# Mixing rounds of a two-block kernel: where the exponential's table is loaded, and three steps in another order

## The chip, the cores and the metric

The kernel runs on one core of a Trainium2 chip. The metric is the device time of one launch in microseconds (us), median of several runs; lower is better. Five engines work side by side, each with its own queue of instructions, and wait for one another by semaphores: TensorE (PE; its weight loads are PEld), VectorE (DVE), ScalarE (ACT), GpSimd (POOL), and SyncE (SP), which here issues nearly all transfers.

## The reference

Two transformer-like blocks on 512 tokens of width 1024, all in float32. The change touches only the first half of the first block, with 16 meta tokens put in front (528 columns):

```
h   = rms_norm(x) @ w_in            # b, c, h, q, k, v, two gates
y   = b * causal_dwconv(c * h)      # three taps, per channel
z   = q k^T / 8                     # per head, 16 heads of 64
log_fail = log_sigmoid(z) - z, only where s < t     # = -softplus(z)
survive  = sum of log_fail over s < j < t
A   = exp(log_sigmoid(z) + survive), only where s < t
o   = A v
out = (sigmoid(g1) * (y @ w1) + sigmoid(g2) * (o @ w2)) @ w_out
```

Softplus is computed as max(z, 0) + ln(1 + exp(-|z|)), so each head takes an absolute value, an exponential, a logarithm, and later a second exponential for A.

## The kernel before, in words

Every product of activations and weights is made from split numbers: a value is stored as a high half (rounded to the format of the fast matmul) and a low half (value minus high), and three products high x high, high x low, low x high are added up. A weight row of 128 x 1024 comes by one transfer into `WR` (two buffers), ACT copies it to `WH` (`split_hi`, L1403), DVE subtracts to get `WL` (`split_lo`, L1874), and PE may use it. SP issues the transfer of row n once `split_lo` of row n-2 has freed the buffer. Jobs' results lie in two PSUM tiles `J`, used in turn; a reader that is done raises `read_out`.

The mixing stage has eight rounds (m = 0 to 7; round 0 and the last stand alone in the program, the six between are passes of a loop). A round makes, for 128 channels, b, c, h, q, k and v, the convolution `CV` and its product with b in `CT` (stored as `YH`, `YL`), and two heads, the even one (2m) and the odd one (2m+1). The order on each engine is written out by hand and is the same in each round; a round's rows are counted from n = 2 + 8m, its uses of `J` from t = 10m.

For a head, PE makes `scores` into `Z`. ACT's `softplus` takes absolute value (L1473), exponential (L1475) and logarithm (L1477) in `E`; DVE finishes it (L1953); POOL's five selects mask the diagonal blocks (L2520). `fail_hi` on ACT (`LH` L1484, `GH` L1486) and `fail_lo` on DVE (`LATER`, `LL`, `GL`) split the result, and PE's `accumulate` adds the sums to `Z`. ACT's `weight_exp` (L1492) takes the exponential of `Z`, POOL masks it again, `weight_hi` (`AH`, L1499) and `weight_lo` (`AL`) split it, PE's `values` multiplies with v, and `head_out` writes the head's result: high half `OH` on ACT (L1506), low half `OL` on DVE. `OL` is the last reader of that `J` tile, so PE's job n+7 waits for it.

The second half of a round runs so on the three engines (even head's weights, odd head's softplus):

- ACT: splits n+6, n+7, n+8, `weight_exp`, `weight_hi`, split n+9, `YH`, `softplus` of the odd head, `head_out`, `fail_hi`, `q_hi` (`QS`, the next round's q), split n+10, `k_hi_` (`KS`, the next round's k, four copies). The odd head's `weight_exp` and `weight_hi` stand at the top of the next round, around split n+3 of that round.
- DVE: the three taps of `CV` (L2049, L2051), split n+8, `weight_lo`, `CT`, split n+9, `softplus`, `YL`, `head_out`, `fail_lo`, `q_lo` (`QS`, L1934), split n+10, `k_lo` (`KL`, twice).
- PE: `accumulate` even, job n+5, `scores` odd, `values` even, job n+6, job n+7, `accumulate` odd, then the next round's job n, which waits for `KL`.

Behind round 7 come the gates (L1555 on): their first pass takes, on ACT, a sigmoid, a split, a sigmoid, a split, then the last head's `weight_exp`. The kernel's text loads no function tables; the compiler adds the instructions for it, ACT_TABLE_LOAD. In the mixing rounds of the trace one stands ahead of each logarithm (L1477) and one ahead of each `weight_exp` (L1492), 16 each; softplus's own exponential (L1475) has one only in its first use, and absolute values and copies have none there.

Of the kernel before, what the change touches and what calls it, by code (L numbers as in the profile page):

```python
# [18 lines left out]
ACT = mybir.ActivationFunctionType  # L19
AX = mybir.AxisListType  # L20

P = 128
# [133 lines left out]
def val(x):  # L156

    return as_lin(x).value
# [57 lines left out]
def build(nc, weights, cond, params, tokens, bmat, cmat, positions, out):  # L216
    ctx = ExitStack()
    with ctx:
# [6 lines left out]
        def sb(name, shape, offset, dt=F32):  # L225
            return nc.alloc_sbuf_tensor_at(name, shape, dt, offset=BASE + offset)
# [45 lines left out]
        M2 = M1 + 16928  # L272
        IDENT = sb("IDENT", [P, P], M2)
        ONES = sb("ONES", [P, P], M2 + 512)
# [3 lines left out]
        CR = sb("CR", [P, 16], M2 + 3072)  # L278
        CHL = sb("CHL", [P, DT, 2], M2 + 3136, F32R)
        MST = sb("MST", [48, P], M2 + 1024)  # L280
        NP = params.shape[1]
        RSTD = sb("RSTD", [P, 8], M2 + 3200)
        PRM = sb("PRM", [P, NP], M2 + 3360)
# [1111 lines left out]
        def _(act):  # L1395
            def split_hi(n):
                n = as_lin(n)
                if n.base >= N_LAST:
                    return
                act.wait_ge(w_landed[n % RAW], val(16 * (n // RAW) + 16))  # L1400
                if positive(n - SPLIT + 1):
                    act.wait_ge(job_done, val(n - SPLIT + 1))
                act.activation(WH[:, n % SPLIT, :], WR[:, n % RAW, :], ACT.Copy).then_inc(w_hi, 1)  # L1403
# [75 lines left out]
            def fail_hi(h):  # L1479
                h = as_lin(h)  # L1480
                act.wait_ge(lf_masked, val(len(DIAGONAL) * (h + 1)))
                if positive(h):
                    act.wait_ge(cum_done, val(h))
                act.activation(LH[:], E[:], ACT.Copy).then_inc(lf_hi, 1)  # L1484
                act.wait_ge(later_step, val(3 * h + 3))
                act.activation(GH[:], LATER[:], ACT.Copy).then_inc(later_hi, 1)  # L1486
# [14 lines left out]
            def head_out(h, m, t):  # L1501

                h = as_lin(h)
                r = slice(64 * (h % 2), 64 * (h % 2) + 64)
                act.wait_ge(pv_done, val(h + 1))
                act.activation(OH[r, cols(m * L1 + LIVE, KEPT)], JO[as_lin(t) % 2][r], ACT.Copy).then_inc(o_hi, 1)  # L1506

            def mix(m, last=False):
                n, t, h = N_MIX + 2 + 8 * m, T_MIX + 10 * m, 2 * m
                later = m.base or m.reg is not None  # L1510
                if later:
                    weight_exp(h - 1)
                split_hi(n + 3)
                if later:
                    weight_hi(h - 1)
                src = job_result(t + 4, n)
                if positive(m):
                    act.wait_ge(vt_done, val(m))
                act.activation(halves(VT[:]), src, ACT.Copy).then_inc(read_out[(t + 4) % 2], 1)
                split_hi(n + 4)  # L1520
                softplus(h)
                if later:
                    head_out(h - 1, m - 1, t + 5)
                fail_hi(h)
                job_result(t + 6, n + 1)
                if positive(m):
                    act.wait_ge(y_lo, val(m))
                act.activation(halves(CT[:, 0:KEPT]), JK[(t + 6) % 2], ACT.Copy).then_inc(read_out[(t + 6) % 2], 1)
                split_hi(n + 5)
                act.wait_ge(vt_done, val(m + 1))  # L1530
                if positive(h):
                    act.wait_ge(pv_done, val(h))
                act.activation(VH[:, 0:4 * P], J[(t + 7) % 2][:, 0:4 * P], ACT.Copy)
                act.activation(VH[0:META, 4 * P:], J[(t + 7) % 2][0:META, 4 * P:5 * P], ACT.Copy).then_inc(v_hi, 1)
                split_hi(n + 6)
                split_hi(n + 7)
                split_hi(n + 8)
                weight_exp(h)
                weight_hi(h)
                split_hi(n + 9)  # L1540

                act.wait_ge(read_out[slot(t + 9)], nth(t + 9) + 1)
                act.activation(YH[:, cols(m * L1 + LIVE, KEPT)], CT[:, 0:KEPT], ACT.Copy).then_inc(y_hi, 1)
                softplus(h + 1)
                head_out(h, m, t + 10)
                fail_hi(h + 1)
                if not last:
                    q_hi(m + 1, t + 11, n + 6)
                    split_hi(n + 10)
                    k_hi_(t + 12, n + 7)  # L1550
# [34 lines left out]
            for m in range(DT):  # L1585
                n, t = N_OUT + 2 * m, T_OUT + m
# [51 lines left out]
            n = N_DOWN + SPLIT - 1  # L1638
            for m in range(DT):
                t = T_DOWN + m  # L1640
# [217 lines left out]
            for m in range(DT):  # L1858
                n, t = N_OUT2 + m, T_OUT2 + m
# [8 lines left out]
        def _(dve):  # L1868
            def split_lo(n):
                n = as_lin(n)  # L1870
                if n.base >= N_LAST:
                    return
                dve.wait_ge(w_hi, val(n + 2))
                dve.tensor_tensor(WL[:, n % SPLIT, :], WR[:, n % RAW, :], WH[:, n % SPLIT, :].bitcast(F32),  # L1874
                                  ALU.subtract).then_inc(w_lo, 1)
# [73 lines left out]
            def softplus(h):  # L1949

                h = as_lin(h)
                dve.wait_ge(soft_step, val(3 * h + 3))
                dve.scalar_tensor_tensor(out=E[:], in0=ZS, scalar=0.0, in1=E[:],  # L1953
                                         op0=ALU.max, op1=ALU.add).then_inc(sp_ready, 1)
# [30 lines left out]
            def head_out(h, m, t):  # L1985
                h, t = as_lin(h), as_lin(t)
                r = slice(64 * (h % 2), 64 * (h % 2) + 64)
                dve.wait_ge(o_hi, val(h + 1))
                low(OL[r, cols(m * L1 + LIVE, KEPT)], JO[t % 2][r], OH[r, cols(m * L1 + LIVE, KEPT)])\
                    .then_inc(read_out[t % 2], 1)  # L1990

            def mix(m, last=False):
                n, t, h = N_MIX + 2 + 8 * m, T_MIX + 10 * m, 2 * m
                later = m.base or m.reg is not None
                dve.nop().then_inc(read_out[(t + 3) % 2], 1)
                split_lo(n + 3)
                if later:
                    weight_lo(h - 1)
                split_lo(n + 4)
                softplus(h)  # L2000
                if later:
                    head_out(h - 1, m - 1, t + 5)
                else:
                    dve.nop().then_inc(read_out[(t + 5) % 2], 1)
                fail_lo(h)
                split_lo(n + 5)
                dve.wait_ge(v_hi, val(m + 1))
                low(VL[:, 0:4 * P], J[(t + 7) % 2][:, 0:4 * P], VH[:, 0:4 * P])
                low(VL[0:META, 4 * P:], J[(t + 7) % 2][0:META, 4 * P:5 * P], VH[0:META, 4 * P:])\
                    .then_inc(read_out[(t + 7) % 2], 1)  # L2010
                split_lo(n + 6)
                split_lo(n + 7)
                dve.wait_ge(job_done, val(n + 4))
                if positive(m):
                    dve.wait_ge(mod_saved, val(16 * m))
                dve.tensor_copy(MROW[0:2, 0:2 * P], ZT[0:2, 0:2 * P]).then_inc(mod_rows, 1)

                dve.wait_ge(job_done, val(n + 5))
                dve.wait_ge(read_out[slot(t + 6)], nth(t + 6) + 1)
                dve.tensor_tensor(halves(PP[:, 2:2 + KEPT]), JK[(t + 8) % 2], halves(CT[:, 0:KEPT]), ALU.mult)\  # L2020
                   .then_inc(read_out[(t + 8) % 2], 1)
                dve.wait_ge(read_out[slot(t + 8)], nth(t + 8) + 1)
                if later:
                    dve.wait_ge(read_out[slot(t + 9 - 10)], nth(t + 9 - 10) + 1)
                taps(m, cw_mix, DT, conv_step, KEPT)
                split_lo(n + 8)
                weight_lo(h)
                dve.wait_ge(job_done, val(n + 6))
                dve.tensor_tensor(halves(CT[:, 0:KEPT]), JK[(t + 9) % 2], halves(CV[:, 0:KEPT]), ALU.mult)\
                   .then_inc(read_out[(t + 9) % 2], 1)  # L2030
                split_lo(n + 9)
                softplus(h + 1)
                dve.wait_ge(y_hi, val(m + 1))
                low(YL[:, cols(m * L1 + LIVE, KEPT)], CT[:, 0:KEPT], YH[:, cols(m * L1 + LIVE, KEPT)]).then_inc(y_lo, 1)
                head_out(h, m, t + 10)
                fail_lo(h + 1)
                if not last:
                    q_lo(m + 1, t + 11)
                    split_lo(n + 10)
                    k_lo(m + 1, t + 12)  # L2040
# [786 lines left out]
```

## Time and profile before

| what | value |
|---|---|
| median of three runs | 1852.38 us (1851.7 to 1852.97) |
| profiled execution | 1852.97 us, span 1851.2 us |
| PE busy over the span | 1757.1 us, 95% |
| DVE, ACT, POOL busy | 55%, 48%, 19% |
| eight mixing rounds | about 60 to 511 us of the span |

A busy engine in such a table is a mean over many stages; what a stage waits for is read from the stage. All times of events are counted in us from the start of the span. In a timeline a row is one instruction, or several of a kind merged; in brackets stands how long its engine was idle before it, and what ended that.

### The profile page before, as it was taken

The page shows a single profiled execution, that of the slowest core. Times are in us where ns is not written, and L with a number is a line of the kernel's source. Part 1 is how long each engine was busy: PE and PEld are TensorE (multiplying, and loading weights), DVE is VectorE, ACT ScalarE, POOL GpSimd, SP SyncE. Part 2 cuts the span into 40 slices and gives each one's busy share as a digit, 9 for nine tenths or more (in the row PEclk, how much of TensorE's full clock was granted, in tenths as well). Part 3 has the DMA queues.
Part 4 walks back from the last instruction along what each step waited for, and adds up shares of the span by engine and source line. Part 5 has one row for each costly group of instructions (what it writes and reads, how often), then busy time and mean ns, then how long its engine had stood idle before and what let it go on. Part 6 is the DMA issues. An engine that isn't in the chain of part 4 may idle for free.

```text
span 1851.2 us, 30779 instructions
## 1 busy us (share of the span) xinstructions
PE 1757.1 (95%) x11685; PEld 1574.6 (85%) x11685; DVE 1023.7 (55%) x1538; ACT 897.6 (48%) x1213; POOL 359.6 (19%) x520
## 2 busy tenths in 40 slices
PE   5899999999999999999999999999999999999996
PEld 5899999999999998899998888778877777788885
DVE  3455665655633336787565234477577777754443
ACT  3576666666633334333333222367565565633332
POOL 0011101111100003498880784000000000000001
PEclk9999999999999999799999997999999999999998
DMA  3222223222222235244333443665221221233332
GB/s 119 69 68 81 75 72 91 79 65 72 81 80 91 91 124 185 49 145 133 100 130 101 137 135 104 238 171 169 74 74 52 80 74 51 79 103 121 123 97 102
DMA packets 68034, 189.11 MB, mean 102 GB/s; under 512 B 15284, under 2 KB 19572, under 8 KB 67832
## 3 DMA queue, kind: packets, MB, share of 16 engines
q1 hardware_dynamic: 64040, 176.04, 30.2%
q0 software_dynamic: 3920, 12.06, 2.4%
q8 instruction: 49, 0.80, 0.2%
q14 instruction: 25, 0.20, 0.0%
HBM read 165.76 MB, written 19.95 MB: 100 GB/s over the span
## 4 chain that ended last, share of the span: by engine, by line
PE 70%; DVE 9%; ACT 9%; issue 6%; DMA 3%; POOL 1%; SPq 1%; ACTq 0%; DVEq 0%
PE J L870 25%; PE J L1139 17%; PE J L886 7%; PE J L1108 6%; DMA WR<-weights 3%; PE Z L926 2%; PE J L1274 2%; PE J L1264 2%; PE J L1319 2%; DVE WL L1874 2%; POOL E L2520 1%; DVE MX L2396 1%; ACT E L1477 1%; ACT E L1473 1%; PE Z L948 1%
## 5 line engine op out<-in xcount | busy, mean ns | idle before, releaser
L1874 DVE TENSOR_TENSOR WL<-WR,WH 128x1024 fp32r<-128x1024 f32 x271 | 356.3, 1316 | 310.8 <-ACT WH L1403 302.6
L1403 ACT ACTIVATE WH<-WR 128x1024 fp32r<-128x1024 f32 x271 | 285.3, 1054 | 241.7 <-DMA WR<-weights 118.6
L870 PE MATMUL J<-XH,WH 128*128 128x258 f32 (+1 forms) x1376 | 285.6, 289 | 30.8 <-issue 11.0
L870 PE MATMUL J<-XH,WL 128*128 128x258 f32 (+1 forms) x1376 | 281.8, 287 | 0.0
L870 PE MATMUL J<-XL,WH 128*128 128x258 f32 (+1 forms) x1376 | 275.7, 285 | 0.0
L870 PEld LDWEIGHTS J<-XH,WH 128*128 128x128 f32 x1376 | 219.6, 193 | 37.6 <-issue 26.3
L870 PEld LDWEIGHTS J<-XH,WL 128*128 128x128 f32 x1376 | 217.2, 193 | 0.0
L870 PEld LDWEIGHTS J<-XL,WH 128*128 128x128 f32 x1376 | 213.9, 191 | 0.1
L2520 POOL TENSOR_SCALAR_AFFINE_SELECT E<-E 128x128 f32<-128x128 f32 (+2 forms) x160 | 52.2, 364 | 449.3 <-DVE E L1953 239.1
L2538 POOL TENSOR_TENSOR SA<-SQ 128x512 f32<-128x512 f32 (+1 forms) x3 | 3.9, 1314 | 682.0 <-ACT SQ L1659 492.4
L1139 PE MATMUL J<-X2H,WH 128*128 128x512 f32 x168 | 68.8, 410 | 1.7 <-ACT X2H L1671 1.7
L886 PE MATMUL J<-XH,WL 128*128 128x512 f32 x176 | 69.2, 393 | 0.0
L886 PE MATMUL J<-XH,WH 128*128 128x512 f32 x176 | 69.2, 393 | 0.0
L1108 PE MATMUL J<-FH,WH 128*128 128x512 f32 x176 | 68.6, 390 | 0.0
L1108 PE MATMUL J<-FH,WL 128*128 128x512 f32 x176 | 68.5, 389 | 0.0
L1108 PE MATMUL J<-FL,WH 128*128 128x512 f32 x176 | 68.5, 389 | 0.0
L886 PE MATMUL J<-XL,WH 128*128 128x512 f32 x176 | 68.3, 395 | 0.0
L2051 DVE SCALAR_TENSOR_TENSOR CV<-PP,PRM,CV 128x512 f32<-128x512 f32 (+1 forms) x60 | 63.2, 1054 | 8.0 <-DVE CV L2049 1.2
L926 PE MATMUL Z<-ONES,SQ 128*128 128x1 f32 (+2 forms) x316 | 50.1, 292 | 18.5 <-ACT SQ L1409 15.9
L1139 PE MATMUL J<-X2H,WL 128*128 128x512 f32 x168 | 67.1, 399 | 0.0
L926 PEld LDWEIGHTS Z<-ONES,SQ 128*128 128x128 f32 (+2 forms) x316 | 49.9, 269 | 19.5 <-issue 10.6
L1953 DVE SCALAR_TENSOR_TENSOR E<-Z,E 128x1348 f32<-128x1348 f32 x16 | 25.0, 1562 | 73.8 <-ACT E L1477 73.8
(432 smaller groups left out, 4162.9 us busy)
## 6 DMA issues: line engine op xcount, KB each, us to landing
WR<-weights SPq DMA_DIRECT2D x271, 512.0 KB, 3.6
CPS<-cp_dram SPq DMA_DIRECT2D x8, 576.0 KB, 6.0
cp_dram<-CQR POOLq DMA_DIRECT2D x16, 144.0 KB, 2.8
cp_dram<-CQI POOLq DMA_DIRECT2D x16, 144.0 KB, 2.8
X<-tokens SPq DMA_DIRECT2D x4, 528.0 KB, 5.3
H<-tokens SPq DMA_DIRECT2D x8, 264.0 KB, 3.8
bp_dram<-BQR POOLq DMA_DIRECT2D x8, 256.0 KB, 2.3
bp_dram<-BQI POOLq DMA_DIRECT2D x8, 256.0 KB, 3.1
```

What stands on the lines that cost most here:

```text
L870: mm = pe.matmul(o[:, 512 * h:512 * h + half], ws[:, s, w], xs[:, a:a + half], start=(k == 0 and i == 0 and part != WITH_LOW), stop=(k == ...
L886: mm = pe.matmul(J[t % 2][:, 0:SEQ], ws[:, n % SPLIT, w], xs[:, k * L1 + META:(k + 1) * L1], start=(k == 0 and i == 0 and part != WITH_LOW ...
L926: mm = pe.matmul(ZC[0:w, b:b + 1], src[:, b * w:(b + 1) * w], ONES[:, 0:1], start=first and b == 0, stop=last, skip_group_check=True)
L1108: mm = pe.matmul(J[t % 2][:, 0:SEQ], ws[:, n % SPLIT, w], xs[:, k * SEQ:(k + 1) * SEQ], start=(k == 0 and i == 0), stop=(k == FT - 1 and i ...
L1139: mm = pe.matmul(o[:, 0:S2], ws[:, s, w], xs[:, k * S2:(k + 1) * S2], start=(k == 0 and i == 0 and part != WITH_LOW), stop=(k == 7 and i = ...
L1264: mm = pe.matmul(o, ws[:, (n + 1 + 2 * j) % SPLIT, w], xs[:, k * S2:(k + 1) * S2], start=(k == 0 and i == 0), stop=(k == 7 and i == 2))
L1274: mm = pe.matmul(J[turn % 2][:, 0:S2], ws[:, s, w], xs[:, k * S2:(k + 1) * S2], start=(k == 0 and i == 0), stop=(k == LATT - 1 and i == 2))
L1319: mm = pe.matmul(J[(t + 6 + x) % 2][:, P * j:S2], vs[:, P * j:P * (j + 1)], ps[:, j, P * j:], start=(j == 0 and a == 0), stop=(j == 3 and ...
L1403: act.activation(WH[:, n % SPLIT, :], WR[:, n % RAW, :], ACT.Copy).then_inc(w_hi, 1)
L1874: dve.tensor_tensor(WL[:, n % SPLIT, :], WR[:, n % RAW, :], WH[:, n % SPLIT, :].bitcast(F32), ALU.subtract).then_inc(w_lo, 1)
L2051: dve.scalar_tensor_tensor(out=cv, in0=src, scalar=tap, in1=cv, op0=ALU.mult, op1=ALU.add).then_inc(step, 1)
L2520: pool.affine_select(out=d, in_=d, compare_op=ALU.is_gt, fill=0.0, base=base, pattern=[[1, w]], channel_multiplier=-1).then_inc(done, 1)
```

## The change

A tile `EXP1` of one column is added. `load_exp` on ACT takes the exponential of one column of ones into it; nobody reads it. It is called in each round behind each head's `softplus` and the `head_out` that follows. On DVE, the odd head's `head_out` (`OL`) is put ahead of `YL`. On both engines split n+9 moves from behind `weight_hi` (ACT) and behind `CT` (DVE) to behind the odd head's `fail_hi` and `fail_lo`.

```
--- before.py
+++ after.py
@@ -278,6 +278,7 @@
         CR = sb("CR", [P, 16], M2 + 3072)
         CHL = sb("CHL", [P, DT, 2], M2 + 3136, F32R)
         MST = sb("MST", [48, P], M2 + 1024)
+        EXP1 = sb("EXP1", [P, 1], M2 + 3232)
         NP = params.shape[1]
         RSTD = sb("RSTD", [P, 8], M2 + 3200)
         PRM = sb("PRM", [P, NP], M2 + 3360)
@@ -1505,6 +1506,10 @@
                 act.wait_ge(pv_done, val(h + 1))
                 act.activation(OH[r, cols(m * L1 + LIVE, KEPT)], JO[as_lin(t) % 2][r], ACT.Copy).then_inc(o_hi, 1)
 
+            def load_exp():
+
+                act.activation(EXP1[:], ONES[:, 0:1], ACT.Exp)
+
             def mix(m, last=False):
                 n, t, h = N_MIX + 2 + 8 * m, T_MIX + 10 * m, 2 * m
                 later = m.base or m.reg is not None
@@ -1521,6 +1526,7 @@
                 softplus(h)
                 if later:
                     head_out(h - 1, m - 1, t + 5)
+                load_exp()
                 fail_hi(h)
                 job_result(t + 6, n + 1)
                 if positive(m):
@@ -1537,13 +1543,13 @@
                 split_hi(n + 8)
                 weight_exp(h)
                 weight_hi(h)
-                split_hi(n + 9)
-
                 act.wait_ge(read_out[slot(t + 9)], nth(t + 9) + 1)
                 act.activation(YH[:, cols(m * L1 + LIVE, KEPT)], CT[:, 0:KEPT], ACT.Copy).then_inc(y_hi, 1)
                 softplus(h + 1)
                 head_out(h, m, t + 10)
+                load_exp()
                 fail_hi(h + 1)
+                split_hi(n + 9)
                 if not last:
                     q_hi(m + 1, t + 11, n + 6)
                     split_hi(n + 10)
@@ -2028,12 +2034,12 @@
                 dve.wait_ge(job_done, val(n + 6))
                 dve.tensor_tensor(halves(CT[:, 0:KEPT]), JK[(t + 9) % 2], halves(CV[:, 0:KEPT]), ALU.mult)\
                    .then_inc(read_out[(t + 9) % 2], 1)
-                split_lo(n + 9)
                 softplus(h + 1)
+                head_out(h, m, t + 10)
                 dve.wait_ge(y_hi, val(m + 1))
                 low(YL[:, cols(m * L1 + LIVE, KEPT)], CT[:, 0:KEPT], YH[:, cols(m * L1 + LIVE, KEPT)]).then_inc(y_lo, 1)
-                head_out(h, m, t + 10)
                 fail_lo(h + 1)
+                split_lo(n + 9)
                 if not last:
                     q_lo(m + 1, t + 11)
                     split_lo(n + 10)
```

## Rows read from the trace of the kernel before

**Rows 1.** The page's chain that ended last: shares of the span by engine.

```profile
PE 70%; DVE 9%; ACT 9%; issue 6%; DMA 3%; POOL 1%; SPq 1%; ACTq 0%; DVEq 0%
```

**Rows 2.** Waits of PE, 60 to 520: us in total, times, longest us.

```profile
PE J L1009 <- DVE AL L1878: 6.5, 8, 1.1
PE J L870 <- DVE KL L1878: 6.0, 7, 1.0
PE J L870 <- DVE OL L1878: 5.5, 6, 1.4
```

**Rows 3.** Timeline of ACT, round 3: start us, us, instruction, idle before and releaser.

```profile
241.17 1.33 ACT L1484 ACTIVATE LH<-E 128x1348 fp32r<-128x1348 f32 x1 [2.25 <-POOL E L2520]
...
252.59 1.06 ACT L1403 ACTIVATE WH<-WR 128x1024 fp32r<-128x1024 f32 x1 [1.44 <-DMA WR<-weights]
253.66 1.28 ACT L1492 ACT_TABLE_LOAD   x1
254.96 1.30 ACT L1492 ACTIVATE E<-Z 128x1348 f32<-128x1348 f32 x1
...
270.99 1.33 ACT L1484 ACTIVATE LH<-E 128x1348 fp32r<-128x1348 f32 x1 [2.79 <-POOL E L2520]
...
276.80 0.61 ACT L1458 ACTIVATE KS<-J 64x528 fp32r<-64x528 f32 x1 [1.52 <-PE J L870]
```

**Rows 4.** Timeline of DVE, same round.

```profile
255.06 0.75 DVE L2051 SCALAR_TENSOR_TENSOR CV<-PP,PRM,CV 128x516 f32<-128x516 f32 x1 [0.16 <-DVE CV L2051]
255.94 1.22 DVE L1874 TENSOR_TENSOR WL<-WR,WH 128x1024 fp32r<-128x1024 f32 x1
...
269.24 0.69 DVE L1878 TENSOR_TENSOR YL<-CT,YH 128x516 f32 x1
269.84 0.68 DVE L1878 TENSOR_TENSOR OL<-J,OH 64x516 f32 x1
...
274.94 1.40 DVE L1934 SCALAR_TENSOR_TENSOR QS<-J,QS 64x516 fp32r<-64x516 f32 x2
276.37 1.23 DVE L1874 TENSOR_TENSOR WL<-WR,WH 128x1024 fp32r<-128x1024 f32 x1
...
279.30 0.71 DVE L1878 TENSOR_TENSOR KL<-J,KS 64x528 fp32r<-64x528 f32 x1 [0.55 <-ACT KS L1461]
```

**Rows 5.** Timeline of POOL, same round: five selects each.

```profile
239.96 1.18 POOL L2520 TENSOR_SCALAR_AFFINE_SELECT E<-E 128x116 f32<-128x116 f32 x5 [10.98 <-DVE E L1953]
256.32 1.88 POOL L2520 TENSOR_SCALAR_AFFINE_SELECT E<-E 128x116 f32<-128x116 f32 x5 [15.19 <-ACT E L1492]
```

**Rows 6.** Groups of ACT by line, 60 to 700: xcount, busy us, mean ns.

```profile
L1403 ACT ACT_TABLE_LOAD x7 | 9.0, 1283 | 0.1
...
L1593 ACT ACTIVATE SM<-PRM 128x32 f32<-128x32 f32 x1 | 0.2, 231 | 0.0
```

**Rows 7.** Timeline of ACT behind round 7.

```profile
498.77 1.05 ACT L1403 ACTIVATE WH<-WR 128x1024 fp32r<-128x1024 f32 x1
...
501.13 1.30 ACT L1492 ACTIVATE E<-Z 128x1348 f32<-128x1348 f32 x1
```

**Rows 8.** Timeline of DVE in round 7.

```profile
495.38 1.07 DVE L1878 TENSOR_TENSOR GL<-LATER,GH 128x416 fp32r<-128x416 f32 x2
```

**Rows 9.** DMA issues, 484 to 510: KB each, median us from issue to landing.

```profile
WR<-weights SPq DMA_DIRECT2D x4, 512.0 KB, 3.5
```

**Rows 10.** Windows: us; busy PE, PEld, DVE, ACT, POOL; granted clock; DMA share, GB/s.

```profile
151.00:153.00 2.00, 2.00 (x9) 1.99 (x9) 1.37 (x2) 1.63 (x2) 0.00 (x0) 0.58 0.00 0
...
429.00:431.00 2.00, 2.00 (x11) 2.00 (x11) 0.00 (x0) 1.98 (x2) 0.00 (x0) 0.50 0.83 233
...
232.10:287.10 55.00, 51.85 (x414) 49.97 (x414) 32.19 (x45) 37.22 (x40) 6.82 (x20) 1.00 0.26 76
```

**Rows 11.** Chain of waits, 60 to 560: start us, us, what.

```profile
97.05 2.58 PE J L1009 x18
...
150.78 4.17 PE J L1009 x18
```

More of the change, by code:

```diff
@@ L280, in build @@
         MST = sb("MST", [48, P], M2 + 1024)
+        EXP1 = sb("EXP1", [P, 1], M2 + 3232)
         NP = params.shape[1]
@@ L1506, in head_out, with load_exp @@
                 act.activation(OH[r, cols(m * L1 + LIVE, KEPT)], JO[as_lin(t) % 2][r], ACT.Copy).then_inc(o_hi, 1)
+            def load_exp():
+                act.activation(EXP1[:], ONES[:, 0:1], ACT.Exp)
             def mix(m, last=False):
@@ L1523, in mix @@
                     head_out(h - 1, m - 1, t + 5)
+                load_exp()
                 fail_hi(h)
@@ L1539, in mix @@
                 weight_hi(h)
-                split_hi(n + 9)
                 act.wait_ge(read_out[slot(t + 9)], nth(t + 9) + 1)
@@ L1545, in mix @@
                 head_out(h, m, t + 10)
+                load_exp()
                 fail_hi(h + 1)
+                split_hi(n + 9)
                 if not last:
@@ L2030, in mix @@
                    .then_inc(read_out[(t + 9) % 2], 1)
-                split_lo(n + 9)
                 softplus(h + 1)
+                head_out(h, m, t + 10)
                 dve.wait_ge(y_hi, val(m + 1))
                 low(YL[:, cols(m * L1 + LIVE, KEPT)], CT[:, 0:KEPT], YH[:, cols(m * L1 + LIVE, KEPT)]).then_inc(y_lo, 1)
-                head_out(h, m, t + 10)
                 fail_lo(h + 1)
+                split_lo(n + 9)
                 if not last:
```

## The prediction

> **What bounds the kernel now.** I read the chain of waits first: TensorE (PE) holds 70% of it, so only time in which PE stands still can be won [rows 1]. The waits of PE over the eight mixing rounds come next: values waiting for `AL` 6.5 us, a job waiting for `KL` 6.0, a job waiting for `OL` 5.5 [rows 2]. All three lie in the second half of a round, from the even head's `weight_exp` to the end of `k_lo`. The third view, the timelines of round 3 by engine, shows this half as one chain over ScalarE (ACT), VectorE (DVE) and GpSimd (POOL) with PE waiting beside it: split n+8 at 252.59, which a weight transfer released, the table load at 253.66, the exponential at 254.96 [rows 3], its masks [rows 5], `AH`, `AL`, `CT`, `YH`, the odd head's softplus and masks, `LH` at 270.99 [rows 3], and the low halves up to `KL` at 279.30 [rows 4]. The first half hangs on PE's first job and its scores; the change leaves its order as it is.
>
> **Part by part, rounds 1 to 6.**
> *The load at the weights.* The even head's exponential starts 254.96 - 253.66 = 1.30 earlier [rows 3]: scores and split are there by then. The odd head's load goes too, but within a round PE does not wait for those weights.
>
> *The masks behind it.* They would start at 256.32 - 1.30 = 255.02. Five undisturbed selects take 1.18 in all, some 0.24 apart. The five that met the split's subtraction (255.94 to 257.16) took 1.88 and ended at 258.20 [rows 4, 5]: four of them, 0.25 each, came after 257.2, so one was held until the subtraction was over. An earlier start puts four selects before 255.94 and leaves the fifth to wait: the masks end at 257.22, and 0.98 of the 1.30 remains. A tap, at 255.06 to 255.81 [rows 4], lies across them too, and no row has a tap beside a select: held by it as well, they end at 257.40, and 0.80 remains. I take 0.9, in the middle, and keep both ends.
> A rule of the Trainium skill speaks for the lower end: "SBUF — State Buffer", section "Who interferes with whom", says that a vector operation with both inputs in SBUF shuts out a GpSimd operation that reads SBUF until it is over. The subtraction's row agrees; the tap has two such inputs too. By the rule six rounds gain 0.6 us less than my value gives; if it does not hold for the tap, 0.5 more.
>
> *Values.* `AL` comes 0.9 earlier, so PE's wait for it, at most 1.1 [rows 2], falls to 0.1 or 0.2.
>
> *Head's low half first.* `OL` takes the place of `YL`: 269.84 - 269.24 = 0.60 on top of 0.9 [rows 4]. PE's next job can start 1.5 earlier, and its wait for `OL`, 0.9 in these rounds, falls to about 0.4. `YL` comes 0.6 later than it would; the next round's `CT` and the gates are the first to ask for it, much later: nothing.
>
> *The new load and exponential.* 1.28 [rows 3] and for one column about 0.23, the price of the nearest row, 32 columns [rows 6] (between 0.1 and 0.23 it makes no difference here): 1.5. They stand where ACT idles, 2.25 before the even head's `LH` and 2.79 before the odd head's [rows 3]. Hidden, with 0.7 to spare. If masks came so early that this cover was gone, what is missing would go straight into the round.
>
> *Split n+9 moved.* Neither of its old places is a link of the chain above, so leaving them brings nothing. In the new place ACT spends 1.05 between `GH` and `QS`, inside the 1.52 for which it waits before `KS` [rows 3]; `KS` starts when PE is done, about 1.4 earlier. DVE has no such room. `QS` could start at 274.94 - 0.9 = 274.04; now the split comes first (1.2), then `QS` 1.43, split n+10 1.2, two `KL` of 0.65 and 0.71: 279.23, against 279.30 + 0.71 = 280.01 [rows 4]. So 0.78 arrives at PE, and its wait for `KL` grows from 0.95 to about 1.6, because PE itself is done some 1.45 earlier. The transfer that split n+9 releases (load n+11) is issued 12 us later, at 275.3, and lands 3.5 later [rows 9], at 278.8; ACT asks for it after its next exponential, at 279.2: nothing. SP's queue has nothing else due behind it.
>
> Six rounds: 6 x 0.78 = **-4.7 us** (from -3.6 with 0.60 each, to -7.8 if all 1.30 came through).
>
> **Round 0** gains nothing: the eight waits for `AL` [rows 2] are those of rounds 1 to 7 and of the last head. It pays the split in DVE's tail: **+0.2** (0 to 0.3).
>
> **Round 7 and the way out.** Behind it come the gates, where ACT has a split (row n+5 of the gates) ahead of the last head's `weight_exp`; now it stands at 498.77, and that exponential at 501.13 [rows 7]. Its transfer goes into the buffer that split n+9 frees. The DVE half of split n+9 stood long before, ahead of softplus; now it follows `GL`, which ends at 495.38 + 1.07 [rows 8], about 496.5, and would end at 495.9 (0.6 earlier, a middle value between 0 and 0.98). Split until 497.1, issue 0.1, landing 3.5 [rows 9]: 500.75 instead of 498.77. Split 1.05, load 1.28 (the sigmoid has changed the table, so this load stays), exponential at 503.1: **+2.0** (1.6 to 2.6). PE, earlier by 1.2, then waits some 3.5 us for the last `AL`.
>
> **The clock.** Right behind PE's wait for `AL` the granted clock fell to about half in rounds 1 and 6 (0.58 and 0.50 of full speed, the lower of its two levels, 1.2 GHz), while round 3 kept 1.00 over all its waits [rows 10]. The values took 4.17 instead of 2.58 [rows 11]: 1.6 each. With that wait nearly gone I let both falls go. But rounds 1 and 6 had no wait for `OL` (six waits, none in 0, 1 and 6 [rows 2]), 0.9 each, which comes back: 3.2 - 1.8 = **-1.4** (0 to -3.2). The 3.5 us of idle before the last values should bring one fall: **+1.6** (0 to 3.2).
>
> **Sum:** -4.7 + 0.2 + 2.0 - 1.4 + 1.6 = -2.3 us. The profiled execution took 1852.97 (span 1851.2), the highest of the three runs and 0.6 over their median of 1852.38. So **1850.7 us**, 0.1% under the median. What the measurement can tell from no change I put at 0.2%, 3.7 us: below 1848.7 is faster, above 1856.1 slower.
>
> **The rivals.**
> 1. *No fall of the clock anywhere.* For it: round 3 passed three waits of about 1 us without one. Against: the last wait is 3.5. Then -4.7 + 0.2 + 2.0 - 1.4 = -3.9, and down to 1847 if the tap does not hold the masks and both falls had cost their full price: about 1848.5, faster. Chance 0.22.
> 2. *The clock falls behind the longer wait for `KL` in one to three rounds.* PE's idle there grows from 0.95 to 1.6; the falls of now came behind idle of about 1. Against: behind `KL` none came yet, and dense work follows it. Each costs 1.6, since the next round's first half hangs on PE: 1852.3 to 1855.5. Chance 0.17.
> 3. *The same in four rounds or more: slower.* The place is the first job of rounds 1 to 7, the price 1.6 a fall, and it decides from the fourth on: 1850.7 + 4 x 1.6 = 1857.1, with six 1860.3. Chance 0.07.
> 4. *The load stays at the weights all the same*, as one stands at the head of seven passes of the gates, ahead of a mere copy [rows 6]. At the head of a round's pass it would cost nothing (odd head); if it stayed at the even head, the gain of 0.9 is gone, `KL` comes 0.2 later in eight rounds, and the way out is 2.6 late with its fall: 1852.97 + 1.6 + 2.6 + 1.6 = 1858.8, slower. Chance 0.04.
>
> The forecast itself: 0.50.
>
> **How the numbers follow.** The forecast's own range is 1849 to 1852; rival 1 reaches to 1847, rival 2 to 1855.5. Range 1847.2 to 1855.6, which leaves out rivals 3 and 4 and the lowest of 1. Faster: rival 1 and a little of the forecast, 0.23. Slower: 3 and 4, 0.11. Same: 0.66.
>
> **What would show it.** No load ahead of the even head's exponential, one behind each `OH`; the even head's masks ending with the split's subtraction; PE's wait for `AL` near 0.1, for `OL` 0.4, for `KL` 1.6; rounds 1 to 6 each 0.8 shorter; on the way out, ACT waiting for a weight transfer and PE idle over 3 us before the last values. The prediction is wrong if `KL` is not late (then a round gains 1.3), if the way out shows no wait for a transfer, or if the clock falls behind `KL` in many rounds.

## The result and the profile after

The changed kernel takes **1857.72 us** (median of 10 runs, 1854.77 to 1864.36) against 1850.85 for the kernel before in the same sessions (median of 10, 1847.99 to 1853.93): ratio **1.0038**, 95% interval 1.0025 to 1.005. It is slower by 7 us, where 1850.7 was forecast and 1855.6 was the upper end of the range. The profiled execution took 1859.61, its span is 1857.8; against the 1851.2 of before that is 6.6 more.

The page's chain that ended last, shares of the span by engine (after):

```profile
PE 65%; DVE 11%; ACT 9%; issue 8%; DMA 4%; POOL 3%; SPq 1%; ACTq 0%; DVEq 0%
```

Beside [rows 1] PE has given up 5 points; DVE, POOL, DMA and issue took them. Work that stood beside PE has become the chain. Where PE stands still, 60 to 520 (after; us in total, times, longest us):

```profile
PE J L871 <- DVE KL L1884: 13.6, 7, 2.2
PE J L1010 <- DVE AL L1884: 6.1, 8, 3.6
...
PE J L871 <- DVE OL L1884: 3.0, 7, 1.4
```

Beside [rows 2]: the wait for `OL` is 0.26 or 0.27 in the rounds, where it was 0.7 to 0.9, and the last head's is 1.4 as before. The wait for `AL` shrank to 0.2 to 0.6 in the rounds and is 3.6 on the way out. The wait for `KL` rose from 6.0 to 13.6, 7.6 more: what the first two gave in the rounds, some 6.3 together, the third took. Round 3, ACT, DVE and POOL in turn (after; start us, us, instruction, idle before and releaser):

```profile
254.15 1.07 ACT L1404 ACTIVATE WH<-WR 128x1024 fp32r<-128x1024 f32 x1 [1.76 <-DMA WR<-weights]
255.12 1.28 ACT L1493 ACTIVATE E<-Z 128x1348 f32<-128x1348 f32 x1
...
269.10 1.28 ACT L1511 ACT_TABLE_LOAD   x1
270.39 0.20 ACT L1511 ACTIVATE EXP<-ONES 128x1 f32<-128x1 f32 x1
272.32 1.33 ACT L1485 ACTIVATE LH<-E 128x1348 fp32r<-128x1348 f32 x1 [1.73 <-POOL E L2526]
...
277.57 0.61 ACT L1459 ACTIVATE KS<-J 64x528 fp32r<-64x528 f32 x1
```

```profile
256.31 0.75 DVE L2057 SCALAR_TENSOR_TENSOR CV<-PP,PRM,CV 128x516 f32<-128x516 f32 x1 [0.16 <-DVE CV L2057]
257.18 1.34 DVE L1880 TENSOR_TENSOR WL<-WR,WH 128x1024 fp32r<-128x1024 f32 x1
...
270.11 0.68 DVE L1884 TENSOR_TENSOR OL<-J,OH 64x516 f32 x1
270.71 0.78 DVE L1884 TENSOR_TENSOR YL<-CT,YH 128x516 f32 x1
...
276.15 1.22 DVE L1880 TENSOR_TENSOR WL<-WR,WH 128x1024 fp32r<-128x1024 f32 x1
277.40 1.40 DVE L1940 SCALAR_TENSOR_TENSOR QS<-J,QS 64x516 fp32r<-64x516 f32 x2
278.83 1.23 DVE L1880 TENSOR_TENSOR WL<-WR,WH 128x1024 fp32r<-128x1024 f32 x1
280.09 1.42 DVE L1884 TENSOR_TENSOR KL<-J,KS 64x528 fp32r<-64x528 f32 x2
```

```profile
256.46 2.60 POOL L2526 TENSOR_SCALAR_AFFINE_SELECT E<-E 128x116 f32<-128x116 f32 x5 [14.01 <-ACT E L1493]
270.26 2.03 POOL L2526 TENSOR_SCALAR_AFFINE_SELECT E<-E 128x116 f32<-128x116 f32 x5 [11.19 <-DVE E L1959]
```

To compare rounds, count from the start of the even head's absolute value (before, then after), and set the odd head's masks of before beside them:

```profile
232.99 1.30 ACT L1473 ACTIVATE E<-Z 128x1348 f32<-128x1348 f32 x1 [0.17 <-PE Z L971]
234.32 1.30 ACT L1474 ACTIVATE E<-Z 128x1348 f32<-128x1348 f32 x1 [0.17 <-PE Z L972]
269.39 1.57 POOL L2520 TENSOR_SCALAR_AFFINE_SELECT E<-E 128x116 f32<-128x116 f32 x5 [11.19 <-DVE E L1953]
```

The load no longer stands ahead of the exponential, which starts 20.80 in instead of 21.97, 1.17 earlier. Its masks take 2.60 where they took 1.88 [rows 5] and end 24.74 in instead of 25.21: only 0.47 is left. The odd head's masks take 2.03, and in the kernel before, where `YL` stood ahead of `OL`, the same round's took the 1.57 above (e1 below keeps that order and shows 1.56). There the 0.47 ends: `LH` starts 38.00 in, before (270.99) and after. And DVE's tail, from `GL` to `KL` without a pause, holds one split more: `KL` ends 47.19 in instead of 47.02.

**The clock.** The first job behind `KL` in three neighbouring rounds (after; chain of waits, 60 to 560), then windows behind the same three waits (columns as in [rows 10]: the granted clock is the third number from the end):

```profile
170.03 7.53 PE J L871 x48
...
226.50 6.05 PE J L871 x48
...
281.87 7.54 PE J L871 x48
```

```profile
170.60:174.00 3.40, 3.40 (x18) 3.40 (x17) 1.87 (x2) 1.33 (x1) 1.17 (x1) 0.51 0.51 152
226.50:229.90 3.40, 3.40 (x28) 3.40 (x29) 1.23 (x1) 1.94 (x2) 1.93 (x5) 1.00 0.45 145
283.30:286.70 3.40, 3.40 (x18) 3.40 (x17) 1.94 (x2) 0.75 (x1) 0.00 (x0) 0.50 0.39 141
```

In four of the seven rounds that begin behind a wait for `KL` the granted clock falls to half, 1.2 GHz, as PE starts again or up to 1.4 us into the job, and the job takes 7.5 instead of 6.05. The waits ahead of the three jobs shown were 2.20, 1.97 and 2.12. In the kernel before these waits were 0.62 to 0.95 and no fall stood behind one.

**The way out** (after, ACT behind round 7, then the window of the last head's values):

```profile
504.93 1.06 ACT L1404 ACTIVATE WH<-WR 128x1024 fp32r<-128x1024 f32 x1 [2.04 <-DMA WR<-weights]
506.01 1.28 ACT L1493 ACT_TABLE_LOAD   x1
507.30 1.30 ACT L1493 ACTIVATE E<-Z 128x1348 f32<-128x1348 f32 x1
```

```profile
512.10:518.90 6.80, 4.74 (x18) 4.66 (x18) 2.99 (x4) 0.64 (x2) 0.00 (x0) 0.50 0.23 80
```

The split waits for its transfer, the exponential is late, PE is idle for 3.63 before the last values, and all of these then run at half clock.

**Where the 6.6 us are.** By the starts of the even heads: round 0, 55.40 to 55.90, +0.5. Rounds 1 to 6, 332.55 to 336.10, +3.5: rounds with the clock at full were 55.0 to 55.2 before and are 54.9 to 55.0 now, so their shape brought some -0.7 in six; four with a fall take 56.3 to 56.9, +6.3 over the others, where two falls before had cost +2.1. From round 7's start to the head's own job on the way out, 55.63 (to 510.80) and 60.21 (to 519.10), +4.6. The remaining -2.0 lies before and behind that stretch, in code that is unchanged; why is open.

### The profile page after: what moved, and what is told of

Its sections match the earlier page's. It is cut to its first block, busy times and chain, and to the rows that moved or that the text cites. A ratio compares the mean times of both kernels' runs of the same rounds, so it can differ in the third digit from the quotient of the medians.

```text
span 1857.8 us, 30796 instructions
## 1 busy us (share of the span) xinstructions
PE 1760.4 (95%) x11685; PEld 1577.6 (85%) x11685; DVE 1024.6 (55%) x1538; ACT 901.1 (49%) x1230; POOL 367.8 (20%) x520
## 4 chain that ended last, share of the span: by engine, by line
PE 65%; DVE 11%; ACT 9%; issue 8%; DMA 4%; POOL 3%; SPq 1%; ACTq 0%; DVEq 0%
PE J L871 21%; PE J L1140 17%; PE J L887 7%; PE J L1109 6%; DMA WR<-weights 3%; POOL E L2526 3%; PE Z L927 2%; PE J L1275 2%; PE J L1265 2%; DVE WL L1880 2%; PE J L1320 2%; DVE E L1959 1%; ACT E L1478 1%; ACT LH L1485 1%; ACT E L1474 1%
## 5 line engine op out<-in xcount | busy, mean ns | idle before, releaser
L2526 POOL TENSOR_SCALAR_AFFINE_SELECT E<-E 128x128 f32<-128x128 f32 (+2 forms) x160 | 61.4, 420 | 446.4 <-DVE E L1959 259.4
```

The source lines that it names most:

```text
L2526: pool.affine_select(out=d, in_=d, compare_op=ALU.is_gt, fill=0.0, base=base, pattern=[[1, w]], channel_multiplier=-1).then_inc(done, 1)
```

## The experiments

In all ratios the kernel before, timed in the same sessions, is the divisor; its medians there were 1849.43 to 1850.85.

**The three parts, each alone and two together.** *e1_load_only* has the change's `load_exp` and nothing else:

```
                 softplus(h)
+                load_exp()                 # and behind head_out of the odd head
                 fail_hi(h)
```

> Only load_exp, the order and split n+9 as before. Theory (masks): the even head's exponential starts 1.2 to 1.3 us earlier, but its masks meet a tap and the split's subtraction and take 2.6 instead of 1.8, so AL comes only 0.5 earlier; masks of the odd head 1.57 as before; PE waits for AL 0.45, for OL 0.85, for KL 0.95; rounds 1 to 6 each 0.45 shorter, way out as before, no fall of the clock behind KL: about 3 us faster than before, ratio 0.9985. Rival (clock alone; the chain itself gains 0.8 a round): masks end 0.9 earlier, rounds 0.8 shorter, ratio 0.997. Rival (the new exponential costs): LH later, ratio over 1.

Measured: 1843.52 us, ratio **0.9969** (0.9957 to 0.998). Its even and odd masks in round 3, and PE's waits:

```profile
254.58 2.61 POOL L2527 TENSOR_SCALAR_AFFINE_SELECT E<-E 128x116 f32<-128x116 f32 x5 [13.81 <-ACT E L1493]
268.38 1.56 POOL L2527 TENSOR_SCALAR_AFFINE_SELECT E<-E 128x116 f32<-128x116 f32 x5 [11.19 <-DVE E L1960]
```

```profile
PE J L871 <- DVE KL L1885: 5.6, 7, 0.9
...
PE J L1010 <- DVE AL L1885: 3.5, 8, 0.7
```

The exponential comes 1.2 earlier and 2.61 of masks eat half of it; the odd masks stay at 1.56. The wait for `AL` halves, rounds shorten from 55.1 to 54.5, and the two falls behind `AL` [rows 10] are gone. So the load's move is a gain by itself, and twice the 0.9985 expected: the falls that went, which had cost 2.1, were not in that sum. That the shorter wait removed them is likely and not shown, for e2 and e3, where the wait for `AL` is as long as before, have only one such fall each.

*e2_split_only* moves split n+9 on both engines and leaves the rest.

```
                 weight_hi(h)
-                split_hi(n + 9)
 ...
                 fail_hi(h + 1)
+                split_hi(n + 9)            # DVE: from behind CT to behind fail_lo
```

> Only split n+9 moved. Theory: waits for AL (1.0) and OL (0.9) as before, KL 0.2 later in each round with PE waiting 1.2 for it, rounds 0.2 longer; way out: the last head's exponential 2.5 later behind a transfer, PE idle 2.5 before the last values and a fall of the clock there: 4 to 6 us slower, ratio 1.0025. Rival (the loss needs the table load too, by an early PE): no change in the rounds and in the way out, ratio 1.000.

Measured: 1854.35, ratio **1.0034** (1.0022 to 1.0047). PE's waits:

```profile
PE J L1010 <- DVE AL L1882: 8.4, 8, 2.4
PE J L871 <- DVE KL L1882: 6.7, 7, 1.1
```

Rounds take 55.1 to 55.4 and the wait for `KL` is hardly longer: PE itself is late enough here to cover the split. The cost shows on the way out, a wait for `AL` of 2.4 and half clock behind it: from round 7's start to the head's own job 58.7 against 55.6. That is 3.0 of some 5 to 6; the profiled execution does not place the rest.

*e3_order_only* puts `OL` ahead of `YL`.

```
                 softplus(h + 1)
+                head_out(h, m, t + 10)
                 dve.wait_ge(y_hi, val(m + 1))
                 low(YL ...)
-                head_out(h, m, t + 10)
```

> Only OL ahead of YL. Theory: YL now runs against the odd head's masks, which take 2.03 instead of 1.57, LH 0.46 later; OL 0.6 earlier, PE waits 0.3 for it; AL's wait stays 1.0; KL at most 0.1 different, PE waits 1.4 for it; rounds and total unchanged within 0.1 a round, ratio 1.000 (1.002 if the clock falls behind KL). Rival (YL's place costs nothing): masks 1.57, rounds 0.5 shorter, ratio 0.998.

Measured: 1845.19, ratio **0.9976** (0.9967 to 0.9985), which I had not expected (1.000). Three lines of DVE and one of POOL, round 3:

```profile
268.24 0.68 DVE L1883 TENSOR_TENSOR OL<-J,OH 64x516 f32 x1
268.84 0.78 DVE L1883 TENSOR_TENSOR YL<-CT,YH 128x516 f32 x1
...
277.10 1.42 DVE L1883 TENSOR_TENSOR KL<-J,KS 64x528 fp32r<-64x528 f32 x2
```

```profile
268.39 2.04 POOL L2525 TENSOR_SCALAR_AFFINE_SELECT E<-E 128x116 f32<-128x116 f32 x5 [11.19 <-DVE E L1958]
```

The odd masks go from 1.57 to 2.04 as in the changed kernel, and in the rounds without a fall in either kernel (3 to 5) `LH` starts 0.4 to 0.55 later than before; yet `KL` ends 0.46 to 0.59 earlier there. In the kernel before, DVE pauses ahead of both `KL` for `KS` (0.46 and 0.55, the second in [rows 4]), and `KS` copies the result of PE's own job, which `OL` held back. The earlier `OL` releases that job: `KS` starts 43.11 into round 3 instead of 43.81, and DVE runs from `GL` to `KL` without a pause. The price of the order is hidden as long as the tail has such pauses to give up.

*e4_load_and_order* is the changed kernel with split n+9 in its old places.

```
                 weight_hi(h)
+                split_hi(n + 9)            # DVE: behind CT
 ...
                 fail_hi(h + 1)
-                split_hi(n + 9)
```

> The whole change but for split n+9, which stays in its old places. Theory: masks 2.6 and 2.03, LH as before the change, but DVE's tail is free of the split: KL 1.0 earlier, PE waits 0.95 to 1.0 for it, rounds 1.0 shorter, way out as before, no falls behind KL: 6 us faster than before, ratio 0.997. Rival (the masks alone ate the gain): KL as late as in the changed kernel, rounds not shorter, ratio 1.000 or above.

Measured: 1840.85, ratio **0.9957** (0.9944 to 0.997): the split's move alone turns a gain of 0.4% into a loss of 0.4%, some 15 us; expected was 0.997. The start of `KS` in round 3:

```profile
272.98 0.60 ACT L1459 ACTIVATE KS<-J 64x528 fp32r<-64x528 f32 x1 [0.45 <-PE J L871]
```

Rounds 1 to 6 take 53.5 to 54.1 against 54.9 to 55.0 in the changed kernel's rounds without a fall, 1.2 less, and a split's low half is 1.22. `KS` waits for PE again, as before, and does not in the changed kernel (277.57 above); DVE runs from `GL` to `KL` without a pause in both, with one split less here. The wait for `KL` is 0.7 to 1.0, and no fall stands behind it or behind `AL`.

**The way out by itself.** *e5_last_round_old*: the changed kernel, but round 7 keeps split n+9 in its old places.

```
+                if last:
+                    split_hi(n + 9)        # behind weight_hi; DVE behind CT
 ...
+                if not last:
                     split_hi(n + 9)
```

> The changed kernel, but split n+9 of round 7 stays in its old places. Theory (two costs of the moved split, in the rounds and on the way out): rounds as in the changed kernel (KL wait 2, falls of the clock behind it), way out without the wait for a transfer: the last head's exponential 2.0 to 2.4 earlier, PE's wait before the last values under 0.6, no fall there: 4 us less than the changed kernel, ratio to before about 1.002. Rival (the way out is hidden by the gates): the time of the changed kernel, 1.004.

Measured: 1853.95, ratio **1.0014** (1.0004 to 1.0024). The last head's exponential on ACT, and PE's waits:

```profile
502.21 1.30 ACT L1493 ACTIVATE E<-Z 128x1348 f32<-128x1348 f32 x1
```

```profile
PE J L871 <- DVE KL L1887: 13.6, 7, 2.2
...
PE J L1010 <- DVE AL L1887: 3.8, 8, 0.6
```

Without the wait for a transfer PE's idle ahead of the last values falls from 3.6 to 0.6, and the time falls by 0.24% of 1851, 4.4 us, give or take 3 by the intervals of the two ratios. In the profiled executions the stretch from round 7's start to the head's own job takes 55.1 instead of 60.2. That is what the way out costs. The wait for `KL` is as long as before the edit.

**What fills the tail.** *e6_yl_early* puts `YL` ahead of the odd head's softplus, *e7_k_first* puts split n+10 behind the k copies on both engines; the rest is the changed kernel.

```
+                dve.wait_ge(y_hi, val(m + 1))      # e6
+                low(YL ...)
                 softplus(h + 1)
 ...
                     q_lo(m + 1, t + 11)            # e7, the same on ACT
-                    split_lo(n + 10)
                     k_lo(m + 1, t + 12)
+                    split_lo(n + 10)
```

> The changed kernel, but YL stands ahead of the odd head's softplus on DVE, where DVE is idle, so that no subtraction from SBUF runs beside the odd head's masks. Theory: masks 1.18 instead of 2.03, LH and KL 0.85 earlier, PE's wait for KL 1.2 instead of 2.0, rounds 0.85 shorter, fewer falls behind KL: 1847 us, ratio to before 0.998 to 1.000. Rival (masks are not held by YL): masks stay 2.03, no change against the changed kernel, 1.004.

> The changed kernel, but split n+10 stands behind the keys (k_hi, k_lo) on both engines. Theory: DVE's tail is one subtraction shorter, KL 1.25 earlier, PE waits 0.8 for it instead of 2.0, rounds 1.25 shorter, and with the long wait the falls of the clock behind it are gone (4 or 5 of seven rounds now): 1842 us, ratio to before 0.996, although the way out stays 2 us late. Rival (falls have another cause than that wait): falls stay, 1849 us, ratio 1.000.

Measured: e6 1847.75, ratio **0.998** (0.9969 to 0.9991); e7 1845.47, ratio **0.9979** (0.9969 to 0.9988). The odd masks and the wait for `KL` of e6, then the waits of e7:

```profile
265.72 1.18 POOL L2526 TENSOR_SCALAR_AFFINE_SELECT E<-E 128x116 f32<-128x116 f32 x5 [11.19 <-DVE E L1959]
```

```profile
PE J L871 <- DVE KL L1884: 8.5, 7, 1.3
```

```profile
PE J L871 <- DVE KL L1884: 5.6, 7, 0.9
PE J L1010 <- DVE AL L1884: 5.6, 6, 3.6
```

With `YL` away from them the odd masks take the undisturbed 1.18, 0.85 less, and the wait for `KL` falls by 0.7. With a split out of the tail it falls by 1.1, to 0.6 to 0.9 as before. In neither does the clock fall behind `KL`; both gain about 0.6% on the changed kernel and still pay for the way out (3.6 in e7). For e7 0.996 was expected.

*e8_lo8_behind* leaves only the tap beside the even masks: the changed kernel with split n+8's low half behind `CT`.

```
                 taps(m, cw_mix, DT, conv_step, KEPT)
-                split_lo(n + 8)
                 weight_lo(h)
 ...                                        # CT
+                split_lo(n + 8)
                 softplus(h + 1)
```

> The changed kernel, with the low half of split n+8 on VectorE moved from ahead of AL to behind CT, so that of VectorE's two operations beside the even head's masks only the tap is left. Theory (both the tap and the subtraction hold the masks, and what sets the time is PE's wait for KL with the falls of the clock behind it): the even masks fall from 2.6 to about 1.9 us, AL comes some 0.7 earlier, and PE's wait for AL (0.3 to 0.4) goes; but the work in VectorE's tail is the same, and PE is done earlier, so the wait for KL stays near 2 us and the clock still falls behind it in about half of the rounds: ratio about 1.001 (0.999 to 1.003), 1851 to 1856. Rival (the held masks are what costs): the whole 0.7 comes through in seven rounds and the falls go, ratio 0.996 or less. Rival (the tap does not hold the masks): the masks take 1.18.

Measured: 1848.81, ratio **0.9998** (0.9983 to 1.0013). Even masks, and the wait for `KL`:

```profile
251.48 1.63 POOL L2526 TENSOR_SCALAR_AFFINE_SELECT E<-E 128x116 f32<-128x116 f32 x5 [13.89 <-ACT E L1493]
```

```profile
PE J L871 <- DVE KL L1884: 13.5, 7, 2.1
```

Beside the tap alone the masks take 1.63, between the undisturbed 1.18 and the 2.60 of tap and subtraction: both hold them. The wait for `KL` stays, as expected, but rounds without a fall drop from 55.0 to 54.1, more than I had allowed: the whole chain from the masks to `KL` moves up, so in the changed kernel it is this chain that sets a round. Only two falls stand behind `KL` here.

**The wait for `KL` by itself.** *e10_kl_late* is the kernel before with two idle reductions on DVE ahead of split n+10, which nothing reads.

```
                     q_lo(m + 1, t + 11)
+                    dve.tensor_reduce(out=XTRA[:, 0:1], in_=IDLE2, op=ALU.max, axis=AX.X)
+                    dve.tensor_reduce(out=XTRA[:, 1:2], in_=IDLE2, op=ALU.max, axis=AX.X)
                     split_lo(n + 10)
```

> The kernel before with two idle maxima over 1024 columns on DVE ahead of split n+10 (results unused), nothing else changed: it makes KL late without the table load, the order or split n+9. Theory: about 1.0 of their 2.3 us goes into DVE's own waits there, PE's wait for KL grows from 0.95 to 2.0 or 2.3, rounds 1.2 longer, and the clock falls behind KL in two to five of seven rounds, 1.5 each; way out as before: 11 to 16 us slower, ratio 1.006 to 1.009. Rival (the falls came from the changed load or order): rounds longer, but no fall behind KL, ratio 1.0045.

Measured: 1864.4, ratio **1.0067** (1.0046 to 1.0088). Wait for `KL`, and the windows behind the third and the fifth of its seven waits:

```profile
PE J L872 <- DVE KL L1880: 13.3, 7, 2.2
```

```profile
231.20:234.60 3.40, 3.37 (x28) 3.40 (x29) 1.23 (x1) 1.97 (x3) 2.20 (x5) 1.00 0.35 137
...
344.90:348.20 3.30, 3.28 (x16) 3.30 (x17) 1.23 (x1) 1.87 (x3) 2.19 (x5) 0.50 0.33 128
```

Without any part of the change, waits for `KL` of 1.48 to 2.25 bring half clock into six of the seven jobs behind them; two to five were expected. Over rounds 1 to 7 of the profiled executions of this study: of the waits in after, e5, e8 and e10, 1.4 to 2.25 long, 14 of 28 had a fall behind them; of those in before and the eight others (e9 and e11 below included), 0.6 to 1.35 long, none of 63. The length of the wait is not all: behind waits for `AL` of 0.80 to 1.06 (before, e2, e3 and e10, six each) the clock fell in 7 of 24 cases.

**A better version.** *e9_best* is e4 with `YL` right behind `CT`, split n+8's low half behind `YL`, and its high half on ACT between the even exponential and `AH`. *e11_yl_k* is e4 with `YL` early and split n+10 behind k, as in e6 and e7.

```
-                split_hi(n + 8)            # e9
                 weight_exp(h)
+                split_hi(n + 8)
                 weight_hi(h)
```

> The load moved and OL ahead of YL, split n+9 left in its old places; besides, YL stands right behind CT on VectorE, the low half of split n+8 behind YL, and its high half between the even head's exponential and AH on ScalarE. Theory: with the exponential no longer behind a split it starts at 19.8 to 20.0 us after the even head's Abs instead of 20.5; the odd masks take 1.18; the tail of VectorE is shorter by YL, so KL ends with PE's own work and its wait falls from 0.9 to 0.3 or less: against the same kernel without these moves (0.9957) some 0.6 to 0.9 us a round in six rounds, ratio 0.9925 to 0.994, 1837 to 1840. Rival (PE's own job n+7 sets KL's time, since QS and KS follow it): KL's wait stays at 0.7 or more, ratio 0.9955 to 0.997.

> The load moved and OL ahead of YL, split n+9 left in its old places; besides, YL ahead of the odd head's softplus on VectorE, and split n+10 behind k on both engines. Theory: VectorE's tail is shorter by YL and by a split, 0.7 and 1.2, more than PE's wait for KL of 0.7 to 1.0; that wait falls to 0.2 or less, 0.8 us a round in seven rounds: ratio about 0.993, 1837 to 1839. Rival (KS waits for PE's job n+7 and KL follows it by its two copies, so the tail no longer matters): KL's wait stays at 0.6 to 0.7, ratio 0.995 to 0.996. Rival (split n+10 behind k delays the odd head's exponential in the next round, and the first jobs there): the rounds are no shorter, ratio 0.996 or more.

Measured: e9 **1832.96**, ratio **0.9912** (0.9892 to 0.9931); e11 1840.64, ratio 0.9948 (0.993 to 0.9966). PE's waits of e9:

```profile
PE J L871 <- DVE KL L1885: 5.7, 7, 0.9
...
PE J L1010 <- DVE AL L1885: 0.2, 1, 0.2
```

In both the wait for `KL` stays at 0.6 to 1.0, as their rivals said: emptying the tail further brings nothing, since `KS` and `KL` follow PE's job (in round 3 DVE pauses ahead of `KL` for `KS` in both, as in the kernel before). e11 is no better than e4. e9 gains all the same, by the first of the reasons given and not by the last: the exponential no longer stands behind a split that waits for a transfer (19.8 in instead of 20.5), PE waits for `AL` no more, and rounds fall to 52.9. Its three moves were not timed apart.

## Why the prediction was wrong, by its own steps

Three steps failed. The masks behind the earlier exponential let 0.47 of it through, where 0.9 was taken. A later `YL` was to cost nothing, and it cost those 0.47 again; by these two the six rounds gained some 0.7 instead of 4.7. And no fall of the clock was taken behind the longer wait for `KL`, where four came.

- *The load at the weights* was right: 1.05 to 1.5 earlier in rounds 1 to 7. So was *The new load and exponential*: 1.28 and 0.20, hidden by the 1.73 for which ACT still waits before the odd head's `LH` (0.73 at the even head, 242.49). Rival 4 (the load stays) is out: 16 loads stand behind `OH`, and one alone is left at the weights, on the way out.
- *The masks behind it* was too high: 0.47 came through, not 0.9, and less than the lower end, 0.80. Tap and subtraction each hold the selects, 2.60 in all with both and 1.63 with the tap alone. The rule cited there, in the Trainium skill's "SBUF — State Buffer", section "Who interferes with whom", held for both; the lower end had counted too few selects behind the subtraction: it took one, and in round 3 the third select, held for 1.26, and two more ended behind it.
- *Head's low half first* was right for `OL` (0.26 of wait left, 0.4 forecast) and wrong in its last sentence, that a later `YL` costs nothing. I asked who reads `YL`, and not what runs beside it. `YL` has two inputs in SBUF, moved behind `OL` it meets the odd head's masks in their middle, and they take 2.03 instead of 1.57. e3 and e6 show it (2.04 with it there, 1.18 without it). That rule of the Trainium skill, which I had applied to the even head alone, says the same.
- *Split n+9 moved* is where these two errors arrive. The working of the tail was right: one split more, no pause, `KL` set by DVE. But it began from a tail 0.9 earlier, and `LH` came no earlier at all in round 3: 0.47 won at the even head, 0.47 lost at the odd one (in the other five rounds it came up to 0.2 earlier). The forecast end of `KL`, 279.23, plus that 0.9 is 280.13; measured 280.18 (281.51 less the later start of the round, 1.33). So 6 x 0.78 became some 0.7 in six rounds, and the wait for `KL` 2.0 instead of 1.6.
- *The clock* failed on what it left out. The two falls behind `AL` did go and were worth 2.1, where 1.4 was forecast. Behind the 2.0 of `KL` came four new ones, 1.3 to 1.9 a round: rival 3, to which I gave 0.07. Its place and its price are what was measured; e10 shows that a late `KL` brings them without any part of the change. That its time, 1857.1 with four, comes close to 1857.72 is luck in part: it holds the whole -4.7 of the rounds, of which 0.7 came, it counts from 1852.97 where the kernel before has a median of 1850.85 in the same sessions, and it leaves out the -2.0 in unchanged code. The argument against it, that none came behind `KL` yet, rested on waits under 1 us.
- *Round 7 and the way out* had the mechanism right, a split that waits for a transfer: the exponential 2.45 late, 2.0 forecast (1.6 to 2.6). The fall behind it cost 2.1 up to the head's job and lasted into that job; 1.6 was taken. e5 measures both together at some 4.4, forecast 3.6. The head's own job starts at half clock or soon falls to it in e5 and e11 too, where no transfer is late, so that part is not the transfer's alone.
- *Round 0* was 0.2, measured +0.5.

By size: the six rounds and their clock were forecast at -6.1 and came to +3.5, 9.6 apart (5.6 of it the clock, -1.4 and +4.2, and 4.0 the rounds' shape, -4.7 and -0.7); the whole execution was forecast at -2.3 and came to +6.6, 8.9 apart. Open is why waits of the same length are followed by half clock in one round and not in the next (four of seven after, two of seven in e5 and in e8), and so whether the loss is always 7 us: the ten runs spread over 9.6 us.

## What to carry to other kernels

An instruction moved to where its engine has time is not free if another engine's operation runs there: ask for each moved operation both who waits for its result and what it runs beside. A slack found in the profile of before belongs to the kernel before; when the same change makes the waiting engine earlier, recount the tail, and price the clock for a wait that gets longer than any the profile shows. The parts of a change are worth timing apart: two of the three here were gains, and the third cost more than both gave.

## What was not expected of the hardware

- A wait of PE for `KL` of 1.4 to 2.25 us is followed by half clock in 14 of 28 cases here, as PE starts again or up to 1.4 us into the job: the cost lies in the job behind the wait (7.5 instead of 6.05), in addition to the wait.
- DVE's operations are stretched too when they start among POOL's running selects: in round 3 the subtraction took 1.34 and `YL` 0.78 there. In the kernel before, where each had started ahead of the selects, they took 1.22 and 0.69 [rows 4].
- A load stays in force across the loop's back edge: with the one-column exponential behind every logarithm, the exponential at the top of a round's pass has no load of its own (one of 16 `weight_exp` has one).
